# A two-layer pooling and attention trunk: the first tile's mixer in more buffers, activation traffic on another queue, and matmuls in a new order

## The diff under test

- The first tile's four window units get buffers of their own: units 0 and 1 use memory of `actb` (`FIRST`), which is not yet in use. VectorE first fills all four units, then sums units 0 and 3, and gives them out in the order 0, 3, 2, 1. TensorE issues five of the eight mixer matmul pairs before the first norm matmul.
- The loads of x for tiles 0, 1 and 2 are the first on SyncE's queue; GpSimd's casts wait until tile 0 has landed. Four of the 21 casts for layer 1 follow the first four weight pieces.
- The later loads and stores of h are issued by ScalarE, at fixed places of its input projection loop, and no longer by SyncE.
- The output projection starts with 18 gates' matmuls of two output chunks and then the last four gates' of both (`out_first`). In the pooling frames the norms' matmuls are spread singly between output matmuls. In the attention frames 9 and 3 output matmuls follow the two score groups of a head pair, where 6 and 6 did.

```diff
@@ -186,8 +186,19 @@
         CH = (6, 7, 4, 5, 2, 3, 0, 1)
         SET = {3: 0, 2: 1, 1: 0, 0: 1}
 
+        FIRST = [actb.reshape([128, FC * 512])[:, 2112 * k:2112 * k + 2112].bitcast(F32).rearrange("p (i t) -> p i t", i=2)
+                 for k in range(5)]
+
+        def win(m, u):
+
+            if m == 0 and u < 2:
+                return FIRST[0:3] if u == 1 else FIRST[3:5] + FIRST[3:4]
+            return WIN[SET[u]]
+
         def units(m, u):
 
+            if m == 0:
+                return {0: 1, 3: 2, 2: 3, 1: 4}[u]
             return 4 * m + 4 - u
...
-            load_h(0)
+            for f in range(3):
+                load_x(f)
             for i in range(NPIECE0):
                 off, ncols = COLS[order[i][0], 0, order[i][2]]
                 s = i % NSLOT
                 sp.wait_ge(l_c[s], 16 * (i // NSLOT + 1))
                 sp.dma_start(out=wbf_d[:, off:off + ncols], in_=wslot[s][:, 0:ncols]).then_inc(st_w[s], 16)
-                if i == 1:
-                    load_h(1)
-                if i == 10:
-                    load_h(2)
...
             for i in range(NPIECE0, len(order)):
                 kind, f, k = order[i]
-                if kind == "in" and f >= 1:
-                    if f - 1 < NT:
-                        if k == 4:
-                            store_h(f - 1)
-                        if k == 7 and f >= 1 and f + 2 < NF:
-                            load_h(f + 2)
-                    elif k == 9:
-                        store_h(f - 1)
-                if kind == "q" and k == 1 and f - 2 >= NT and f + 1 < NF:
-                    load_h(f + 1)
...
             def out_projection(f, lo, hi):
 
-                for n in range(lo, hi):
-                    d, kc = divmod(n, FC)
+                out_mms(f, [divmod(n, FC) for n in range(lo, hi)])
+
+            def out_first(f):
+
+                out_mms(f, [(d, kc) for (lo, hi) in ((0, 18), (18, FC)) for d in range(2) for kc in range(lo, hi)])
+
+            def out_mms(f, which):
+                for d, kc in which:
...
-                    if d == 0:
+                    if d < 2:
                         pe.wait_ge(g_act, 22 * f + kc + 1)
...
             def pool_window(f):
                 m = f + 1
-                out_projection(f, 0, 44)
-                for c in range(4):
+                out_first(f)
+                pool_mms(m, 0, 4)
+                for c in range(8):
                     norm_mm("P", f + 2, c)
-                pool_mms(m, 0, 2)
-                for c in range(4, 8):
-                    norm_mm("P", f + 2, c)
-                pool_mms(m, 2, 4)
-                out_projection(f, 44, 66)
+                    out_projection(f, 44 + 3 * c, 47 + 3 * c)
                 pool_mms(m, 4, 8)
-                out_projection(f, 66, 88)
-                for c in range(3):
+                out_projection(f, 68, 80)
+                for c in range(8):
                     norm_mm("N", m, c)
-                out_projection(f, 88, 110)
-                for c in range(3, 8):
-                    norm_mm("N", m, c)
-                out_projection(f, 110, 176)
+                    out_projection(f, 80 + 5 * c, 85 + 5 * c)
+                out_projection(f, 120, 176)
...
                 for sp in range(2):
                     scores(t, 0, sp)
-                    out_projection(f, 6 * sp, 6 * sp + 6)
+                    out_projection(f, *((0, 9), (9, 12))[sp])
                 for c in range(8):
                     if c + 1 < 8:
                         for sp in range(2):
                             scores(t, c + 1, sp)
-                            n = 2 * c + 2 + sp
-                            out_projection(f, 6 * n, 6 * n + 6)
+                            n = 12 * c + 12
+                            out_projection(f, *((n, n + 9), (n + 9, n + 12))[sp])
...
@@ -526,11 +507,11 @@
             for c in range(8):
                 norm_mm("P", 0, c)
             pe.wait_ge(l_pw, 16)
-            for j in range(8):
-                pool_mms(0, j, j + 1)
-                if j >= 1:
-                    norm_mm("N", 0, j - 1)
-            norm_mm("N", 0, 7)
+            pool_mms(0, 0, 5)
+            for c in range(8):
+                norm_mm("N", 0, c)
+                if c < 3:
+                    pool_mms(0, 5 + c, 6 + c)
...
@@ -538,14 +519,37 @@
                 elif f + 1 < NF:
                     attention_window(f)
                 else:
-                    for d in range(8):
+                    out_first(f)
+                    for d in range(2, 8):
                         out_projection(f, 22 * d, 22 * d + 22)
-                        if d >= 1:
-                            norm_mm("F", f, d - 1)
+                        if d == 2:
+                            norm_mm("F", f, 0)
+                        norm_mm("F", f, d - 1)
...
         def scalar_program():
+            def load_h(f):
+                act.wait_ge(st_h[f % 3], 16 * (f // 3))
+                if f >= NT:
+                    g = f - NT
+                    act.wait_ge(st_h[g % 3], 16 * (g // 3 + 1))
+                src = x_d[f] if f < NT else h1_d[f - NT]
+                for half in range(2):
+                    act.dma_start(out=hb[f % 3][:, 4 * half:4 * half + 4, :],
+                                 in_=src[:, 2048 * half:2048 * half + 2048]).then_inc(l_h[f % 3], 16)
+
+            def store_h(f):
+                if f < NT:
+                    act.wait_ge(v_y, 8 * f + 8)
+                    act.dma_start(out=h1_d[f], in_=hb[f % 3][:, :, :]).then_inc(st_h[f % 3], 16)
+                else:
+                    if f < NF - 1:
+                        act.wait_ge(g_fin, 8 * (f - NT) + 8)
+                    else:
+                        act.wait_ge(v_fin, 8)
+                    act.dma_start(out=out_d[f - NT], in_=hb[f % 3][:, :, :]).then_inc(st_h[f % 3], 16)
...
             def in_projection(l, f):
+
+                out_at, in_at = (1, 9) if f <= NT else (12, 20)
                 for jj in range(FC):
                     k = 22 * f + jj
+                    if f > 0 and jj == out_at:
+                        store_h(f - 1)
+                    if f > 0 and f + 2 < NF and jj == in_at:
+                        load_h(f + 2)
...
+                    elif m == 0:
+
+                        act.wait_ge(v_fx, 2 * units(0, 3))
                     else:
 
                         act.wait_ge(v_p, units(m, 1))
-                        if m == 0:
-                            act.wait_ge(v_fx, 8)
...
-            unit_in(0, 3)
-            unit_in(0, 2)
-            unit_sums(3)
+            for u in (3, 2, 1, 0):
+                unit_in(0, u)
+            unit_sums(0, 0)
+            unit_sums(0, 3)
+            unit_out(0, 0)
             unit_out(0, 3)
-            unit_in(0, 1)
             unit_out(0, 2)
-            unit_in(0, 0)
-            unit_sums(0)
             unit_out(0, 1)
-            unit_out(0, 0)
...
+            EARLY = 4
+
+            def cast_columns(i):
+                lo = L1_OFF + i * CASTC
+                hi = min(NW, lo + CASTC)
+                pool.dma_start(out=wbf_d[:, lo:hi], in_=wall_d[:, lo:hi]).then_inc(l_cast, 16)
+
             def cast_layer1(f, jj):
-                mine = [i for i in range(NCAST) if 1 + i * CT // NCAST == f]
+                mine = [i for i in range(EARLY, NCAST) if 1 + (i - EARLY) * CT // (NCAST - EARLY) == f]
...
+            pool.memset(halo[:, :, :], 0.0).then_inc(g_ini, 1)
+            pool.wait_ge(l_h[0], 32)
             pool.dma_start(out=poolw[:, :], in_=wall_d[:, 0:2048]).then_inc(l_pw, 16)
             for i in range(NSLOT):
                 cast_piece(i)
-            pool.memset(halo[:, :, :], 0.0).then_inc(g_ini, 1)
+            for i in range(EARLY):
+                cast_columns(i)
...
```

More of the change, by code:

```diff
@@ L214, in sync_program, with load_x @@
         def sync_program():
[L215 to L221, removed]
-                for half in range(2):
[L223 to L235, removed]
+            def load_x(f):
+                for half in range(2):
+                    sp.dma_start(out=hb[f][:, 4 * half:4 * half + 4, :],
+                                 in_=x_d[f][:, 2048 * half:2048 * half + 2048]).then_inc(l_h[f], 16)
             def piece_free(i):
@@ L285, in sync_program @@
                 sp.dma_start(out=wslot[s][:, 0:ncols], in_=wbf_d[:, off:off + ncols]).then_inc(l_w[s], 16)
-            store_h(NF - 1)
             for i in range(3):
@@ L364, in pool_mms @@
                     if m == 0:
-                        pe.wait_ge(v_fx, 8 - 2 * g)
+                        pe.wait_ge(v_fx, 2 * units(0, g))
                     for kc in range(2):
@@ L697, in scalar_program @@
                     rstd("F", f)
+            store_h(NF - 1)
         def fixes(f, jj):
@@ L710, in unit_in @@
             def unit_in(m, u):
[L712 to L716, removed]
+                X = win(m, u)[0]
+                if m == 1 and u >= 2:
+                    dve.wait_ge(v_p, 4)
```

(33 more changed lines are left out.)

## The program it belongs to

```python
def pool_mixer(h, w, b, scale):            # windows 2/4/8/16 over 4 channel groups
    csum = jnp.cumsum(h.astype(jnp.float32), axis=1)
    for gi, win in enumerate(POOL_WINDOWS):
        c = csum[..., gi * 256:(gi + 1) * 256]
        lo = jnp.pad(c, ((0, 0), (win, 0), (0, 0)))[:, :S]
        outs.append((c - lo) / jnp.minimum(t1, win) - hf[..., gi * 256:(gi + 1) * 256])
    p = jnp.stack(outs, axis=2).astype(h.dtype)
    return (jnp.einsum('bsgc,gcd->bsgd', p, w) + b).reshape(B, S, D) * scale

def swa_sink_attention(h, w_qkv, b_qkv, sinks, w_o):   # 16 query heads, 4 kv heads, window 128
    ...                                                # scores, ALiBi, sink softmax, values, w_o

def conv_glu_ffn(h, w_in, conv_w, conv_b, w_out):
    u = h @ w_in                                       # 1024 -> 5632
    c = depthwise_causal_conv3(u, conv_w) + conv_b
    a, g = c[..., :D_FF], c[..., D_FF:]
    return (a * jax.nn.silu(g)) @ w_out                # 2816 -> 1024

def reference(x, ...):                                 # x: (8, 4096, 1024) float32
    h = x
    for i in range(2):                                 # layer 0: pooling, layer 1: attention
        h = h + mixer[i](rms_norm(h, norm_mix[i]))
        h = h + conv_glu_ffn(rms_norm(h, norm_ffn[i]), ...)
    return rms_norm(h, norm_f)
```

## Where the time went without the edit

| | |
|---|---|
| median of 3 runs | 2718.69 us (2712.57 to 3007.62) |
| profiled execution, its own time | 2716.57 us |
| span of its slowest core | 2715.5 us (cores: 2681.8 to 2715.5 us) |
| TensorE matmul, busy | 2440.2 us, 90% of the span |
| VectorE busy | 1595.1 us, 59% |
| ScalarE busy | 1380.7 us, 51% |
| GpSimd busy | 983.8 us, 36% |
| HBM traffic | read 418.25 MB, written 73.40 MB |
| store of h, 2 MB, from issue to landing | 15.4 us (median of 8) |
| load of h, half of it (1 MB) | 12.9 us (median of 16) |
| weight piece of 1 MB, from the copy | 7.3 us (median of 205) |
| cast to the copy for layer 1, 1 MB written | 17.9 us (median of 21) |
| VectorE tap of 128x511 | 742 ns (1408 of them) |

### One profiled run, no edit

One profiled execution on the slowest core, in us unless ns is written; L12 is line 12 of the kernel. 1 busy time (PEld: TensorE's weight loads), 2 busy tenths in 40 slices (PEclk: granted clock), 3 DMA queues, 4 the chain that ended last, 5 costly groups with the idle time before them and its releaser, 6 DMA issues.

```text
span 2715.5 us, 44474 instructions; the slowest of 8 cores (2681.8 to 2715.5 us)
## 1 busy us (share of the span) xinstructions
PE 2440.2 (90%) x12944; PEld 1141.4 (42%) x12944; DVE 1595.1 (59%) x2284; ACT 1380.7 (51%) x2706; POOL 983.8 (36%) x1106
## 2 busy tenths in 40 slices
PE   1878998989898989989989999999899899999997
PEld 0323343434343434444444454444444444444443
DVE  5654757575757575845646547438347456465473
ACT  2534545454545454554546546537546556465462
POOL 2341626262626261421224325316215223243151
PEclk6889999999999999999999999999999999999998
DMA  8499959585969584526424526346246246244252
GB/s 199 81 220 251 205 172 204 172 188 165 212 163 213 166 211 143 201 81 197 152 75 159 174 72 214 122 124 209 76 139 204 83 138 198 75 162 140 90 198 95
DMA packets 63018, 430.56 MB, mean 159 GB/s; under 512 B 6976, under 2 KB 6976, under 8 KB 24768
## 3 DMA queue, kind: packets, MB, share of 16 engines
q1 hardware_dynamic: 56592, 386.29, 44.9%
q0 software_dynamic: 6192, 41.42, 11.3%
HBM read 418.25 MB, written 73.40 MB: 181 GB/s over the span
## 4 chain that ended last, share of the span: by engine, by line
PE 74%; DMA 12%; ACT 7%; issue 4%; DVE 1%; POOL 1%; ACTq 0%; DVEq 0%; SPq 0%; POOLq 0%
PE ps L318 38%; PE ps L350 18%; DMA wslot<-wbf 7%; PE ps L438 4%; PE ps L511 4%; PE ps L463 4%; DMA wslot<-wall 2%; PE ps L301 2%; ACT win L637 2%; DMA wbf<-wslot 2%; ACT sq L553 1%; ACT win L646 1%; PE ps L410 1%; PE ps L479 1%; PE ps L471 1%
## 5 line engine op out<-in xcount | busy, mean ns | idle before, releaser
L318 PE MATMUL ps<-hn,wslot 128*128 128x512 bf16 x5632 | 1245.9, 383 | 85.5 <-DMA wslot<-wbf 55.0
L796 DVE SCALAR_TENSOR_TENSOR ta<-ps,par_s,ta 128x511 f32<-128x511 f32 (+1 forms) x1408 | 961.8, 742 | 320.7 <-ACT ulast L600 280.4
L318 PEld LDWEIGHTS ps<-hn,wslot 128*128 128x128 bf16 x5632 | 553.9, 99 | 771.3 <-issue 125.6
L595 ACT ACTIVATE ta<-ps,par_s 128x512 f32<-128x512 f32 x704 | 543.2, 777 | 533.8 <-PE ps L318 533.2
L350 PE MATMUL ps<-actb,wslot 128*128 128x512 bf16 x2816 | 654.3, 384 | 20.7 <-POOL actb L973 20.1
L973 POOL TENSOR_TENSOR actb<-ta 128x512 bf16<-128x512 f32 x352 | 451.5, 1283 | 465.5 <-ACT ta L585 459.6
L350 PEld LDWEIGHTS ps<-actb,wslot 128*128 128x128 bf16 x2816 | 266.5, 99 | 351.0 <-issue 62.8
L963 POOL TENSOR_TENSOR ta<-ta,corr 128x4 f32<-128x4 f32 x308 | 100.9, 327 | 741.9 <-DVE ta L796 741.3
L553 ACT ACTIVATE sq<-h 128x512 bf16<-128x512 f32 x320 | 185.6, 621 | 292.3 <-PE ps L301 128.0
L1053 POOL TENSOR_TENSOR win<-win,etab_s 128x512 bf16<-128x512 f32 x120 | 138.7, 1156 | 345.8 <-ACT win L637 345.8
L585 ACT ACTIVATE ta<-ta 128x512 f32<-128x512 f32 x352 | 223.7, 636 | 56.2 <-POOL ta L963 47.8
(11 more groups left out here) (67 smaller groups left out, 1396.9 us busy)
## 6 DMA issues: line engine op xcount, KB each, us to landing
wslot<-wbf SPq DMA_DIRECT2D x205, 1024.0 KB, 7.3
wslot<-wbf SPq DMA_DIRECT2D x120, 704.0 KB, 4.5
wbf<-wall POOLq DMA_DIRECT2D x21, 1024.0 KB, 17.9
h<-x SPq DMA_DIRECT2D x16, 1024.0 KB, 21.6
hmid<-h SPq DMA_DIRECT2D x8, 2048.0 KB, 15.4
h<-hmid SPq DMA_DIRECT2D x16, 1024.0 KB, 12.9
out<-h SPq DMA_DIRECT2D x8, 2048.0 KB, 9.4
wslot<-wall POOLq DMA_DIRECT2D x11, 1024.0 KB, 22.2
```

What stands on the lines that cost most here:

```text
L318: mm = pe.matmul(ps[ch % 6][:, :], wslot[s][:, kc * 512 + sub * 128: kc * 512 + sub * 128 + 128], hn[:, kc, :], start=(kc == 0), stop=(kc ...
L595: act.activation(out=TA[k % 4][:, ag, :], in_=ps[ch % 6][:, :], func=AF.Identity, bias=pc(cb_col(l, jj, ag)), scale=pc(cw_col(l, 2, jj, ag ...
L796: dve.scalar_tensor_tensor(out=TA[k % 4][:, ag, sh:512], in0=ps[ch % 6][:, 0:512 - sh], scalar=pc(cw_col(l, tap, jj, ag)), in1=TA[k % 4][: ...
```

## Expected

The prediction took TensorE to bound the kernel (busy 2440.2 of 2715.5 us), with its 275 us of waiting to be won. Its terms, 12 + 35 + 25 + 15 + 12 - 15 = 84 us, gave 2635 us, range 2598 to 2682.

## Timing with the edit

The edit saved 2.4% of the run time.

| | before | after |
|---|---|---|
| undisturbed runs | 2712.57 to 2721.15 us | 2650.34 and 2654.97 us |
| span of the slowest core, profiled execution | 2715.5 us | 2653.9 us |
| TensorE matmul, busy | 2440.2 us | 2458.6 us |
| weight piece of 1 MB, from issue to landing | 7.3 us | 6.0 us |
| store of h, 2 MB | 15.4 us | 9.5 us |

The ratio of after to before is 0.9762, with a 95% interval of 0.9731 to 0.9793: about 65 us faster, 2654 us. The median of all five runs of the changed kernel is 2918.37 us, because in three of them one die or both ran at a lower granted clock; the ratio and all other times here leave such runs out.

A forecast was written before the change was run, and what follows sets the result against it.

The forecast's parts named there:

- Waits for copied weights: In the frames, 55.0 us in 10 waits for weight pieces queued behind 2 MB of h; 25 us kept as gain.
- the discount for bandwidth: Weight-piece waits: on ScalarE's queue h shares bandwidth that stays as short, so only 25 of 55.0 us were kept.
- The start: Before and in frame 0: 7 us off x, 11 off the mixer; frame 0 bound by transfers, so 12 us kept.
- Waits for exponentials: Attention frames, 61.1 us in 56 waits: three more output matmuls cover 0.7 of each 1.1 us; 35 us kept.
- Last gates and squares: Two terms: 18 gates' worth of a second chunk covers the gates' waits, 15 us; norms' waits for squares in frames, 12 us.
- Waits for the taps: Where TensorE no longer waits for weights it waits for VectorE's taps (3.0 against 3.5 us); 15 us given back.
- the forecast's way to the slower side: Pooling frames and frame 0: h's transfers and early casts double weight waits, only the exponentials' term stays; about 2720 us.

## Afterwards

### Why the prediction was right in direction and range, and which of its terms were off

The forecast was 2635 us, from a sum of six terms worth 84 us; measured were 65 us (2654 us). The main cause of the outcome is that the traffic of h left SyncE's queue, in which the weight pieces stand. With its loads and stores put back there, at their old places, and all else of the change kept, the kernel took 0.9912 of the time before instead of 0.9762: 41 of the 65 us. Without the four early casts it lost 11 us, with the old split of the attention frames' matmuls 13 us. The first tile's mixer and the pooling frames' new order are worth nothing that was measured. Each was undone by itself. Such a difference is uncertain by 10 or 11 us, so the 13 us are only just clear of nothing and the 11 us stand at the edge, and that the three add up to 65 does not show that they are independent.

- **Waits for copied weights, 25 us forecast, 41 measured.** The reason given was right as far as it went: a weight piece stood behind 2 MB of h in one queue. In each of frames 1 to 6 TensorE waited once, for 6.5 to 7.9 us, for the piece issued right behind the load of h. From 430 to 1040 us a piece of 1 MB took 14.3 us to land (median), and 7.6 us after; with h on the old queue it took 12.3 us again, and the waits were 54.3 us instead of 14.2, which is 40 us by itself.

  The step that was mis-sized is the discount for bandwidth. Bandwidth is short there, as the step said: behind the load of h in frame 3 the DMA share was 0.97, though it was 0.78 over the pooling frames. In frame 7, without casts beside it, the share was 0.62, and the same load in the same queue cost no wait; and without the early casts 28 us of waits came back with h on ScalarE's queue.

  What the move changed is how late a piece comes while the engines are full. Behind the load of h on SyncE's queue it landed in 26.4 to 30.2 us, with h on ScalarE's queue in at most 20.8 to 23.0 us, and an estimate of what TensorE can bear is 21 us (three pieces of 32 matmuls at 222 ns each are ahead of it in the slots). So a few microseconds less of landing took away almost the whole wait. The load of h is also issued 11 us later in its frame than it was, and no run tells the new moment from the new queue. The granted clock of the pooling frames was 0.94 with h on the old queue, 0.98 in the changed kernel and 0.96 before, with 226, 222 and 223 ns for a matmul; how much of the 41 us that is, the runs do not show.

  The Trainium skill, page DMA: Bandwidth & Descriptors, section Issuing engines are not separate DMA queues, says that DMAs from several engines run on the same 16 engines and save only the time of issue. By that rule the move would have won nothing in the waits, and the runs show otherwise: the bandwidth was indeed not raised (189 GB/s before and after), but the piece behind the load of h landed sooner. The same page, section Queues, rings and completion order, has each DMA engine take its queue rows in turn, packet by packet; that agrees with a piece that no longer has to let the whole load of h go first.
- **The start, 12 us forecast, nothing measured from it, and 11 us from the early casts.** That the two numbers are alike is luck. The forecast said that the first projection matmul would come 18 us sooner (78.39 to 60.18 us measured) and that frame 0, bound by transfers, would swallow part. It swallowed nearly all: after 240 us TensorE was 16 matmuls ahead, about 4 us. With the old mixer put back the first projection matmul came 13.7 us later and the kernel was not slower (0.9737 against 0.9762). The early casts stood in the forecast as a cost only. They are that in frame 0: without them it was 56 matmuls further at 240 us. But in the frames behind it the waits for copied weights rose by 28 us without them. The landing of x, 5 us sooner, was not undone by itself.
- **Waits for exponentials, 35 us forecast, 13 measured.** The wait did fall by 31 us, as three matmuls more per round would have it. The step that failed was to count a fallen wait as time won. TensorE was busy for 14 us longer with the new split than with the old one, and 12.1 us of it are the value matmuls: with only three output matmuls ahead of them the 16 of a head pair mostly took 1.3 to 1.5 us instead of 1.06, because each had a wait of its own. With those 16 waits cut to two, the value matmuls took 1.06 us, a round 5.61 us instead of about 6.1, and the kernel 27 us less than the changed one (0.9663 of the time before).
- **Last gates and squares, 15 + 12 us forecast, none measured.** Both waits fell, the gates' by 20.1 us, the squares' by 42.2 us. But 20 us of the squares' are ahead of frame 0 and came with the first tile's mixer, which won nothing; and in the frames the mixer's matmuls now come together and wait for ScalarE's output of the mixer, 25.6 us in 14 waits, and TensorE was busy 7 us longer. With the old order put back the kernel took 2650.7 us, a single time, against 2650.34 and 2654.97. The forecast had no term for what the mixer's matmuls lose when those around them are moved away.
- **Waits for the taps, 15 us given back by forecast, none measured.** They were 21.0 us and are 21.3: VectorE's 3.0 us for four taps against TensorE's 3.5 us was enough.

The forecast's errors have both signs (27 and 22 us too much, 16 and 15 us too little), so that the total lay 19 us off and within the range is in part luck. Of the forecast's way to the slower side one half happened: the early casts did hold up frame 0. The other, that h on a second queue would take bandwidth from the weights and double their waits, did not. The 2720 us given for that way do not follow from its terms either: 2719 + 55 - 35 is 2739 us.

### What to carry to other kernels

Where DMA engines are full, put large transfers that are needed late on another queue than small ones that are needed soon: 41 us of 2719 hung on that and on the moment of the load. Where they were not full (frame 7) the shared queue cost nothing, so read the DMA share of the very stretch, not the average, and compare a piece's landing with the time that the engine can bear. A wait that falls in the profile is not time won until the busy time of the same engine is read beside it; here the split took 31 us off a wait and 13 off the kernel. Before speeding up a stretch, look at what bounds the next one: a transfer-bound frame swallowed 13.7 us whole.

### What the runs showed of the hardware that was not expected

A wait ahead of a short matmul has a price on TensorE even when it is long satisfied. In the changed kernel the 1008 value matmuls of 128x128, with a wait each, were busy for 89.5 us; with 128 waits in all they took 66.7 us, as much as the 1008 sums beside them, which have no such waits (66.7 us). That is 0.026 us for each of the 880 waits left out, and in one group of sixteen about 0.03 us (1.47 against 1.06 us, 0.41 / 14). The waits were satisfied: the two that were kept wait for the last of the same masks, and nothing came later. With six matmuls of 128x512 ahead of the group instead of three the 1008 took 77.4 us, so this was partly hidden. The rows show TensorE as busy during it, not as waiting. That the queue runs ahead of the array during long matmuls and so hides its waits is the reading that fits, and it is not shown; only the waits were changed in the run.
